# Moving one weight-rounding step per head pair on ScalarE, in the chunked-attention stage of a two-block network

**Profile.** One profiled execution on the slowest core, in us unless ns is written; L12 is line 12 of the kernel. 1 busy time (PEld: TensorE's weight loads), 2 busy tenths in 40 slices (PEclk: granted clock), 3 DMA queues, 4 the chain that ended last, 5 costly groups with the idle time before them and its releaser, 6 DMA issues.

```text
span 1926.1 us, 22691 instructions
## 1 busy us (share of the span) xinstructions
PE 1908.9 (99%) x9056; PEld 1547.2 (80%) x9056; DVE 954.8 (50%) x1671; ACT 724.7 (38%) x1180; POOL 738.0 (38%) x313
## 2 busy tenths in 40 slices
PE   9999999999999999999999999999999999999998
PEld 7777888888888777888888888887777888888887
DVE  6662554442016545274444004796766755555203
ACT  6554422222234455342222224335654343333221
POOL 2333244444452322424444443343312444444442
PEclk9999999999999999999999999999999999999999
DMA  4512132223231222312222332321111223222232
GB/s 162 176 60 84 55 99 95 93 98 98 99 126 61 93 94 77 110 55 99 95 93 97 99 105 93 120 99 66 44 45 62 94 97 99 93 95 97 98 99 88
DMA packets 53305, 178.61 MB, mean 93 GB/s; under 512 B 5808, under 2 KB 8000, under 8 KB 52944
## 3 DMA queue, kind: packets, MB, share of 16 engines
q1 hardware_dynamic: 46928, 165.14, 26.1%
q10 hardware_dynamic: 6272, 12.02, 1.9%
HBM read 175.00 MB, written 6.33 MB: 94 GB/s over the span
## 4 chain that ended last, share of the span: by engine, by line
PE 96%; DVE 2%; ACT 1%; issue 1%; DMA 0%; SPq 0%; POOL 0%; DVEq 0%; ACTq 0%
PE bank L413 26%; PE bank L415 26%; PE bank L414 26%; PE bank L1563 2%; PE bank L1594 2%; PE bank L1548 1%; PE bank L1169 1%; PE bank L1163 1%; PE bank L1164 1%; PE bank L2024 1%; PE bank L1526 1%; PE bank L857 1%; PE bank L912 1%; PE bank L1046 1%; PE bank L1598 1%; PE bank L1040 1%
## 5 line engine op out<-in xcount | busy, mean ns | idle before, releaser
L393 POOL TENSOR_TENSOR wlo<-raw,whi 128x1024 fp32r<-128x1024 f32 x284 | 682.8, 2405 | 1140.1 <-ACT whi L388 1140.1
L388 ACT ACTIVATE whi<-raw 128x1024 fp32r<-128x1024 f32 x286 | 302.8, 1059 | 844.2 <-PE bank L415 813.0
L413 PE MATMUL bank<-hh,whi 128*128 128x512 f32 x1344 | 527.1, 392 | 1.2 <-DVE tmp L526 1.2
L415 PE MATMUL bank<-hh,wlo 128*128 128x512 f32 x1344 | 523.3, 389 | 0.0
L414 PE MATMUL bank<-hl,whi 128*128 128x512 f32 x1344 | 523.2, 389 | 0.0
L413 PEld LDWEIGHTS bank<-hh,whi 128*128 128x128 f32 x1344 | 252.3, 188 | 63.1 <-issue 9.8
L415 PEld LDWEIGHTS bank<-hh,wlo 128*128 128x128 f32 x1344 | 252.3, 188 | 52.6
L414 PEld LDWEIGHTS bank<-hl,whi 128*128 128x128 f32 x1344 | 252.4, 188 | 52.0 <-issue 0.5
L526 DVE TENSOR_TENSOR tmp<-bank,rs 128x512 f32<-128x512 f32 x154 | 105.3, 689 | 237.4 <-PE bank L415 223.5
L413 PE MATMUL bank<-fh,whi 128*128 128x512 f32 (+1 forms) x504 | 194.5, 386 | 0.0
L415 PE MATMUL bank<-fh,wlo 128*128 128x512 f32 (+1 forms) x504 | 194.5, 386 | 0.0
(11 more groups left out here) (304 smaller groups left out, 2475.3 us busy)
## 6 DMA issues: line engine op xcount, KB each, us to landing
raw<-stream SPq DMA_DIRECT2D x307, 512.0 KB, 3.4
bias_scratch<-rel_scratch ACTq DMA_DIRECT2D x1, 4096.0 KB, 18.1
biasB<-bias_scratch ACTq DMA_DIRECT2D x16, 256.0 KB, 2.8
w<-w_in ACTq DMA_DIRECT2D x2, 1024.0 KB, 5.8
x<-x_in SPq DMA_DIRECT2D x3, 512.0 KB, 9.3
out<-y SPq DMA_DIRECT2D x8, 128.0 KB, 1.9
out<-y ACTq DMA_DIRECT2D x8, 128.0 KB, 2.1
x<-x_in SPq DMA_DIRECT2D x2, 256.0 KB, 5.9
```

The costliest lines, as they stand in the source:

```text
L388: e.activation(slot[u][0][:, :], raw[u % 2][:, :], ACT.Copy).then_inc(*w_hi.done(u))
L393: e.tensor_tensor(slot[u][1][:, :], raw[u % 2][:, :], slot[u][0][:, :].bitcast(F32), ALU.subtract)\
L413: e.matmul(o, wh, h, start=first, stop=False)
L415: return e.matmul(o, wl, h, start=False, stop=last)
```

**Timings so far.**

- median of 3 runs: 1928.37 us (1927.95 to 1928.8)
- profiled execution: 1928.37 us, span 1926.1 us
- TensorE busy: 1908.9 us (99%)
- VectorE, ScalarE, GpSimd busy: 954.8, 724.7, 738.0 us
- granted TensorE clock: 1.0 of full
- chain that ended last: PE 96%, DVE 2%, ACT 1%, issue 1%

**Task.**

```python
def chunked_mixer(h, k_band, v_band, w_q, rel_table, w_o):
    q = (h @ w_q).reshape(B, n_c, CHUNK, B_HEADS, B_HEAD_DIM)       # 16 heads of 64
    ...
    s = jnp.einsum('bnqhd,bnkhd->bnhqk', q, k_band)
    s = s * (B_HEAD_DIM ** -0.5) + bias[None, None]
    s = jnp.where(valid[None, :, None, None, :], s, -jnp.inf)
    p = jax.nn.softmax(s, axis=-1)
    o = jnp.einsum('bnhqk,bnkhd->bnqhd', p, v_band).reshape(B, S, B_HEADS * B_HEAD_DIM)
    return o @ w_o
```

**Change tried.** In stage B, a third `round_unit` stands at the end of `b_first_act`, and in the loop over pairs the one that stood between the exponentials and the copies out of PSUM is gone; behind the copies there are now two, for all pairs but the last. The last pair has none. The number of rounds in the stage stays 17 after the first layer's join, and their order stays the same.

```diff
@@ b_first_act
             if k in (1, 4, 6):
                 round_unit(e)
-        for _ in range(2):
+        for _ in range(3):
             round_unit(e)
@@ b_act
             if more:
                 load_bias(e, p + 1, 0)
                 load_bias(e, p + 1, 1)
-            round_unit(e)
             if p:
                 e.wait_ge(*mixed.at(("B", p - 1)))
             pair_spread_act(e, ("B", p), PTB)
             if more:
+                round_unit(e)
                 round_unit(e)
```

**Predicted.** TensorE was taken to bound stage B, working without a gap, with the exponentials just in time. Six pairs at 4.1 us plus 5.4 us in pair 0 made 30 us, so 1958 us, range 1951 to 1969.

**Outcome.** Run time went up by 1.7%.

| | before | after |
|---|---|---|
| median of 4 runs | 1928.59 us | 1962.07 us (1960.85 to 1962.93) |
| profiled execution, span | 1926.1 us | 1959.8 us |
| TensorE busy | 1908.9 us | 1923.0 us |
| chain that ended last | PE 96%, ACT 1% | PE 93%, ACT 2% |

The ratio is 1.0174, with a 95% interval of 1.0156 to 1.0192: 33.5 us slower. The order of the instructions on TensorE, VectorE, GpSimd and SyncE is unchanged; only ScalarE's differs.

What follows compares the result with a forecast made beforehand.

Steps and rivals of the forecast that it cites:

- That the rounding would wait, and in which pairs: Stage B: moved rounding of kB(p+2) waits until TensorE projects kB(p+1); costs time in pairs 0 to 6, none before pair 7.
- The price of a pair: Pairs 1 to 6: exponentials start 7.2 us later, TensorE resumes at about 669.0 instead of 664.88, 4.1 us lost each.
- The price of pair 0: Pair 0: the table load of 1.28 us also falls behind the rounding, making 5.4 us lost.
- The sum: Loss over pairs 0 to 6: 6 x 4.1 + 5.4 = 30 us, so 1958 us.
- a lower TensorE clock in the new gaps: Upward risk: new gaps may lower TensorE's clock for a while; no row prices it, no size given.
- The slack is 1.9 us.: Pair 1 before the change: last normalising ends at 660.88 us, transposes start at 662.77, so 1.9 us slack.
- VectorE, the copies and GpSimd have slack behind that.: Behind TensorE's later restart in each pair, these have slack, so nothing gives the lost 4.1 us back.
- The other side: Slot released a unit earlier than read, roundings finish before the scores, time stays 1928 us; chance of the same 0.03.

**Why the prediction was right, and what its sum left out.**

**What made the kernel slower.** The moved rounding needs a weight slot that TensorE frees only at the end of the projection of the next pair's keys, and ScalarE runs in program order, so the exponentials behind it start some 7 us later relative to the scores (668.81 - 659.65 = 9.2 us after the first of them in pair 1, against 2.1); TensorE, which has only about 2 us of other work left when the keys are done, stands until the probabilities are normalised. The kernel went from 1928.6 to 1962.1 us. With all roundings at the new place and a third slot that is free in time, it took 1928.05 us: the wait is the cause, the place is not. In that kernel with the third slot, the wait alone put ahead of the exponentials, with no rounding between, cost 22 us (ratio 1.0115). By their rows, the rounding ahead of the exponentials (0.97 us in each of seven pairs) and the table load (1.28 us) add 8 us in the changed kernel; the last 3 us of the 33.5 were not taken apart.

**That the rounding would wait, and in which pairs.** The prediction read in the rows of the old place what released the rounding: the matmul that ends the projection of the next keys, 0.1 us before. It held. ScalarE idled 9.27 us ahead of the moved rounding in pair 1, released by that same matmul. Pairs 0 to 6 became longer, and pair 7 and all that follows did not (within 0.24 us over 1165 us).

**The price of a pair.** The prediction put it at 4.1 us, by the chain from rounding to exponentials, normalising and the last seven transposes. Measured at full clock: 21.84 - 17.98 = 3.86 us, so the estimate was 0.24 us long. The rounding began where it was put, 8.19 us after the scores, but the exponentials started 0.97 us behind it and not 1.06, the way from them to the end of the normalising took 5.97 us and not 6.02, and the transposes left over took 0.80 us and not 0.9. The last was an error in the sum: seven twentieths of 2.35 us are 0.82.

**The price of pair 0.** The prediction put it at 5.4 us, with the load of ScalarE's table for the exponentials (1.28 us) behind the rounding. The load did fall there (643.17 rounding, 644.25 load, 645.54 first exponential). With the rounding moved in pair 0 only, that pair took 5.26 us more, and TensorE went on 0.81 us after the last normalising, as in the pairs at full clock (0.80). In the changed kernel it took 6.66 us more, at a granted clock of 0.86: there TensorE went on 1.49 us after the last normalising, with its next matmuls still at the lower clock. The 1.4 us between the two are the clock's.

**What the sum left out.** The sum was 30 us, and the loss 33.5. The prediction named a lower TensorE clock in the new gaps as a risk and put no number on it; that was the missing term. Six pairs at 3.86 us are 23.2 us, but pairs 1 to 6 lost 26.6: 3.45 us went to the three pairs with a granted clock of 0.93. With the 1.4 us of pair 0 the clock took some 4.8 us. The prices of the pairs were 1.6 us too long together (6 x 0.24 and 0.14 in pair 0), so a part of the nearness of 1958 to 1962 is luck: two errors of opposite sign. With unused matmuls filling the gap, pairs 1 to 6 took 21.84 us each at a clock of 1.00, and the kernel 1958.06 us, 4.0 us less, although the fill itself was too long in pair 0.

**"The slack is 1.9 us."** That was too small as a reading of how late the exponentials may be. It was measured from the end of the second head's normalising to the first transpose, but the first transposes need only the first head. With the third slot the exponentials started 2.1 us later than before, and the pair took the same 17.98 us. An estimate from the rows: TensorE went on at 664.88 us, and 0.80 us of transposes behind the last normalising would have let that end at 664.08 instead of 660.88, so the slack was about 3.2 us. The forecast did not hang on it, as its sum goes by the end of the normalising.

**"VectorE, the copies and GpSimd have slack behind that."** True of the changed kernel, but with nothing to spare: in pair 1 GpSimd's step ran from 668.98 to 671.34, and the first normalising began at 671.33 and took its usual 1.27 us. The prediction had worked out no such margin, so that this step held is luck. It is not true in general. With the roundings at their old places and only the wait put ahead of the exponentials, GpSimd's step fell on the second head's normalising, which then took 3.41 us, and the kernel took 1977.3 us. Of these 49 us, 22 are the wait as measured with GpSimd's step elsewhere, and 7 x 2.1 = 15 would be the longer normalising; the rest goes with a granted clock of 0.86 to 0.93 in all seven pairs, and was not taken apart.

**The other side.** The strongest way that the prediction named for the change not to cost time was a slot released one unit sooner. In the changed kernel it was not, as the release at the end of the next keys shows. The third slot made it so, and the time then was 1928 us, as was said of it.

**What to carry to other kernels.**

Before an instruction is moved forward on an in-order engine, look at what released it in its old place: if that event comes later than the new place, the move brings nothing forward and only puts the wait ahead of all that follows. Here the release stood in one row of the timeline, the bracket behind the rounding, and it gave 30 of the 33.5 us that were lost. To start such a step sooner, first give it a buffer that is free sooner.

**What the runs showed of the hardware that was not expected.**

**GpSimd holds up some steps of VectorE for the length of an instruction.** With only the wait added to the kernel before, four normalising steps took 3.41 us with a GpSimd step of 2.35 us among them, and 1.27 us without; with the third slot, a small VectorE step of 0.17 us took 2.28 us when GpSimd was at work. The Trainium skill, "SBUF — State Buffer", section "SBUF: two separate sides", says that VectorE and GpSimd share a port pair, which a GpSimd step, or a VectorE step with two inputs from SBUF or in a mode that uses both ports, holds to its end while the other engine blocks; the trace agrees in the length, as both stretches were 2.1 us, nearly GpSimd's 2.35 us. Steps of VectorE that read PSUM were not held up: in pair 1 of the changed kernel two of 128x512 ran at 659.77 and 660.49 us, beside a GpSimd step from 658.65 to 661.00, and took 0.69 us each, as one of that size did with GpSimd idle (660.93 us in the kernel before). So the time at which a rounding runs also decides what its GpSimd step will block.

**Gaps of 2 us on TensorE lowered the clock in some pairs and not in others.** Pairs 1 and 2 of the changed kernel had the same 1.98 us before the first transpose; the first kept a granted clock of 1.00, the second fell to 0.93. After the 3.4 us gap of pair 0 the matmuls came slowly at first (timeline of TensorE in the changed kernel):

```profile
653.60 0.63 PE L414 MATMUL bank<-h2l,whi 128*128 128x512 f32 x1
654.02 0.63 PE L415 MATMUL bank<-h2h,wlo 128*128 128x512 f32 x1
654.45 0.46 PE L413 MATMUL bank<-h2h,whi 128*128 128x512 f32 x1
654.75 0.39 PE L414 MATMUL bank<-h2l,whi 128*128 128x512 f32 x1
654.98 0.40 PE L415 MATMUL bank<-h2h,wlo 128*128 128x512 f32 x1
```

They start 0.42 us apart and then 0.23, which is nearly a factor of two: the lower of the clock's two levels and then the higher. The Trainium skill, "TensorE: Matmul & The Clock Gate", section "What's actually happening", says that the clock is either 1.2 or 2.4 GHz, by how busy TensorE has been; the trace agrees with two levels, 0.42 and 0.23 us from one start to the next. What decided between pairs 1 and 2 no run here shows.
